# The last token tile before the experts: rows normalised by ScalarE, stored ahead of the third expert's weights, transposes inside the projection

## The diff under test

The last tile's rows are multiplied by ScalarE and no longer by GpSimd. Both of the tile's stores move from ScalarE's queue to SyncE's, in front of the third expert's w3; its w2 waits until the first gather has landed. The first four transposes move into the middle of the projection's second half, and the squares go ahead of the second copy of transposed rows. The two buffers for gathered rows are no longer cleared.

```diff
@@ filler
-        5: [("xnb", n - 1), ("xsq", n - 1)] * old + ...
+        5: [("xnb", n - 1), ("xsq", n - 1)][::-1 if n == NT else 1] * old + ...
@@ sync engine
             load_part(sp_, w1s[2], "w1", 2 * P, w1_in[2])
-            wait_full(sp_, ("o1", NT - 1))
+            wait_read(sp_, ("o1", NT - 1))
+            sp_.dma_start(O["y"][(NT - 1) * P:NT * P, :], xres).then_inc(x1_last, 16)
+            sp_.wait_ge(xn_ok, NT)
+            sp_.dma_start(xn_dram[(NT - 1) * P:NT * P, :], xn).then_inc(xn_last, 16)
             load_part(sp_, w3s[2], "w3", 2 * P, w3_in[2])
+            sp_.wait_ge(xe_in[0], 16)
             load_part(sp_, w2s[2], "w2", 2 * P, w2_in[2])
@@ tensor engine, step
                         if key == ("o1", NT - 1) and k == KD // 2:
                             ranks_ahead()
+                            step(("xna", NT - 1))
@@ tensor engine, loop over fillers
                     for key in filler(n, h):
-                        step(key)
+                        if key != ("xna", NT - 1):
+                            step(key)
@@ scalar engine
                     if (n, h) == (NT, 5):
-                        act.dma_start(O["y"][(NT - 1) * P:NT * P, :], xres).then_inc(x1_last, 16)
-                        act.wait_ge(xn_ok, NT)
-                        act.dma_start(xn_dram[(NT - 1) * P:NT * P, :], xn).then_inc(xn_last, 16)
+                        act.wait_ge(x1_sq, NT)
+                        act.wait_ge(x1_rs, NT)
+                        act.activation(xn, xres, ACT.Copy, scale=rs_x).then_inc(xn_ok, 1)
@@ gpsimd, xsq
                     rsqrt(rs_x, st_x, 1.0, x1_rs, n + 1)
-                    pool.tensor_tensor(xn, xres, rs_x.to_broadcast([P, D]), ALU.mult).then_inc(xn_ok, 1)
+                    if n < NT - 1:
+                        pool.tensor_tensor(xn, xres, rs_x.to_broadcast([P, D]), ALU.mult).then_inc(xn_ok, 1)
@@ gpsimd, ahead of the gathers
             wait_full(pool, ("lg", NT - 1))
-            for s in range(2):
-                pool.memset(xe[s], 0.0).then_inc(xe_clear, 1)
...
             for s in range(2):
-                pool.wait_ge(xe_clear, s + 1)
                 fetch(s, EB, slot_out[0:EB, s:s + 1], xe_in[s])
```

More of the change, by code:

```diff
@@ L228, in filler @@
         4: [("xna", n - 1)] * old + [("ia", n), ("na", n)] * now,
-        5: [("xnb", n - 1), ("xsq", n - 1)] * old + [("ib", n), ("nb", n)] * now + [("qTa", n + 1), ("qTb", n + 1)] * nxt
+        5: [("xnb", n - 1), ("xsq", n - 1)][::-1 if n == NT else 1] * old + [("ib", n), ("nb", n)] * now + [("qTa", n + 1), ("qTb", n + 1)] * nxt
            + [("cqT", n + 2)] * (n + 2 < NT),
@@ L488, in build @@
         w1_in, w3_in, w2_in = [[sem(f"expert_{w}_{i}_in") for i in range(SETS + 1)] for w in ("w1", "w3", "w2")]
-        xe_clear = sem("xe_cleared")
         xe_in = [sem(f"xe{i}_in") for i in range(2)]
```

## The program it belongs to

```python
z = rms_norm(x, g_attn) @ w_in
mix = concat([mla(z), mlstm(z)])
x = x + mix @ w_out                          # (1) residual rows
h = rms_norm(x, g_ffn)                       # (2) normalised rows
expert, gate = hier_route(h)                 # best group of 4, two best of its 8 experts
y = x
for each token, for each of its two experts e:
    y += gate * ((silu(h @ w1[e]) * (h @ w3[e])) @ w2[e])
```

## Where the time went without the edit

| what | value |
|---|---|
| time, median of 3 runs | 1364.0 us (1362.51 to 1366.79) |
| the profiled execution's own time | 1368.84 us |
| its span in the trace | 1367.1 us |
| granted TensorE clock, mean | 0.979 |
| busy share: TensorE, VectorE, ScalarE, GpSimd | 92%, 31%, 24%, 17% |
| moved by the DMA engines | 278.48 MB |
| store of a tile's normalised rows (512 KB), issue to landing: tile before the last | 2.9 us |
| first transposes of gathered rows on TensorE begin | 781.63 us |

### Its profile

The page is one execution under the profiler, slowest core; times in us unless marked ns, Lnnn a source line. Parts: engine busy times, 40 slices in busy tenths (PEclk is TensorE's granted clock), DMA queues, the critical chain, the costliest instruction groups (busy, mean ns, idle before and its releaser), DMA issues.

```text
span 1367.1 us, 37883 instructions
## 1 busy us (share of the span) xinstructions
PE 1252.5 (92%) x16358; PEld 940.5 (69%) x16358; DVE 429.6 (31%) x893; ACT 332.5 (24%) x771; POOL 226.6 (17%) x318
## 2 busy tenths in 40 slices
PE   4999999998999999999998599999999888889894
PEld 2554444446565676666666498999899788888894
DVE  2422412025554464464435631111121111111110
ACT  3431111034444454544443000000000000000000
POOL 1220010103322222211201211111111111111111
PEclk9999999999999999999999799999999999999998
DMA  8611111141201210201126749999999999999992
GB/s 333 236 54 39 70 63 40 45 164 55 79 16 63 79 63 17 79 30 43 70 78 264 315 141 344 359 370 379 371 369 383 381 378 379 383 382 381 383 381 89
DMA packets 44433, 278.48 MB, mean 204 GB/s; under 512 B 9832, under 2 KB 14952, under 8 KB 31548
## 3 DMA queue, kind: packets, MB, share of 16 engines
q1 hardware_dynamic: 36368, 253.75, 47.9%
q0 software_dynamic: 6400, 17.84, 5.5%
q10 hardware_dynamic: 1584, 5.77, 1.2%
HBM read 251.01 MB, written 30.48 MB: 206 GB/s over the span
## 4 chain that ended last, share of the span: by engine, by line
PE 66%; DMA 20%; issue 6%; DVE 2%; ACT 2%; POOL 2%; SPq 1%; POOLq 0%; ACTq 0%; DVEq 0%
DMA arena<-in_w 18%; PE psum L1029 17%; PE psum L1092 15%; PE psum L932 7%; PE psum L1118 6%; PE psum L975 5%; PE psum L1007 3%; PE psum L987 2%; PE psum L806 2%; PE psum L877 2%; PE psum L821 2%; PE psum L1128 1%; PE psum L1083 1%; POOL small L1490 1%; PE psum L918 1%
## 5 line engine op out<-in xcount | busy, mean ns | idle before, releaser
L1092 PE MATMUL psum<-arena 128*64 128x80 f32 (+1 forms) x8192 | 316.1, 238 | 18.7 <-DMA arena<-in_w 15.1
L1092 PEld LDWEIGHTS psum<-arena 128*64 128x64 f32 x8192 | 304.5, 137 | 30.2 <-DMA arena<-in_w 18.3
L1029 PE MATMUL psum<-arena 128*128 128x512 f32 (+1 forms) x576 | 240.6, 576 | 1.7 <-DMA arena<-in_w_in 1.7
L1029 PEld LDWEIGHTS psum<-arena 128*128 128x128 f32 x576 | 108.9, 191 | 125.0 <-issue 124.5
L1118 PE MATMUL psum<-arena 128*64 128x80 f32 (+1 forms) x4096 | 157.6, 238 | 25.8 <-DMA arena<-in_w 20.9
L1118 PEld LDWEIGHTS psum<-arena 128*64 128x64 f32 x4096 | 152.7, 138 | 29.1 <-issue 16.7
L1447 ACT ACTIVATE arena<-psum,slot_gate 96x1024 f32<-96x1024 f32 x32 | 35.5, 1110 | 391.1 <-PE psum L1128 391.1
L932 PE MATMUL psum<-arena 128*128 128x512 f32 x288 | 127.0, 594 | 1.8 <-DVE arena L1923 1.0
L932 PEld LDWEIGHTS psum<-arena 128*128 128x128 f32 x288 | 53.3, 190 | 63.2 <-issue 61.6
L1376 ACT ACTIVATE arena<-psum 16x128 f32<-16x128 f32 (+4 forms) x172 | 57.5, 398 | 128.0 <-PE psum L987 128.0
L1488 POOL TENSOR_SCALAR small<-small 128x2 f32<-128x2 f32 (+4 forms) x44 | 9.5, 216 | 454.5 <-DVE small L1671 163.9
(11 more groups left out here) (232 smaller groups left out, 1256.2 us busy)
## 6 DMA issues: line engine op xcount, KB each, us to landing
arena<-in_w SPq DMA_DIRECT2D x96, 2048.0 KB, 25.5
z_rows<-arena SPq DMA_DIRECT2D x27, 256.0 KB, 2.0
arena<-z_rows SPq DMA_DIRECT2D x9, 768.0 KB, 5.5
arena<-in_w_in SPq DMA_DIRECT2D x3, 2048.0 KB, 21.0
arena<-in_x_rows ACTq DMA_DIRECT2D x9, 512.0 KB, 4.4
arena<-in_xT_rows SPq DMA_DIRECT2D x9, 512.0 KB, 13.8
arena<-in_x_rows SPq DMA_DIRECT2D x9, 512.0 KB, 6.3
arena<-in_w_out SPq DMA_DIRECT2D x1, 4096.0 KB, 14.6
```

The costliest lines, as they stand in the source:

```text
L1029: ins = pe.matmul(o[:, 0:w], xT[n][:, k, :], w_in[:, at_ + k * w:at_ + (k + 1) * w], start=(k == 0), stop=(k == KD - 1))
L1092: ins = pe.matmul(o[c:c + CT, j * EB:j * EB + rows], w[:, k, j * P + c:j * P + c + CT], x[:, k, 0:rows], start=(k == 0), stop=(k == KD - 1))
```

## Timing with the edit

New time over old: 0.9978, so close to no change.

| | before | after |
|---|---|---|
| time, median of 20 runs each | 1366.1 us (1362.51 to 1369.97) | 1363.56 us (1360.74 to 1367.26) |
| ratio, 95% interval | | 0.9978 [0.9968, 0.9988], 3.0 us (1.6 to 4.4) |
| the profiled execution's own time, its span | 1368.84, 1367.1 us | 1362.47, 1360.7 us |

The kernel became faster, by about 0.2%. The first median of before, 1364.0 us, came from three runs; twenty put it 2.1 us higher.

A forecast was written before the change was run, and what follows sets the result against it. The prediction took the last tile's hand-over to the experts as the bound: its store, then VectorE's routing chain. About 5 us gained at the gather and kept to the end gave 1359.0 us, range 1355.0 to 1364.0.

The forecast's parts named there:

- The store stops being the last wait and lands by about 767 us: Last tile's hand-over to the experts: with the third expert's loads behind it, the store lands by about 767, not 775.96.
- VectorE's routing chain loses the 2.0 us in which GpSimd held it up: Ahead of the slot table: dropping both GpSimd jobs gives back 1.2 + 0.8 = 2.0 us on two small VectorE operations.
- The logits come when they did: Projection's end: early transposes and squares delay it by about half a microsecond and save about as much behind it.
- The gain at the gather is about 5 us: First experts' gather: old store landing minus the new slot-table time, 775.96 - (772.85 + 0.19 - 2.0), about 5 us.
- Nothing absorbs it from there: From the gather on: later loads wait for TensorE to release buffers, so the gain of about 5 us is kept.
- The stream of weights starts and ends as much earlier: Experts' weight loads, at a DMA share of 1.01 for most of the rest: start and end 5 us earlier.
- The gather runs into the third expert's weights: Rival at the first gather: it takes 11.85 instead of 4.44 us, giving 7 us back; no separate chance given.

## Afterwards

### Why the prediction was right on the way and too large in size

Measured: 0.9978 of the time before, 3.0 us (1.6 to 4.4), and 3.3 us in a second series. Forecast: 5.0 us, from 1364.0 to 1359.0. The main cause of the gain is that the last tile's normalised rows are no longer stored behind 4 MB of weights: the store lands in 4.7 us instead of 11.9, so the first experts' rows are gathered 4.9 us earlier. With only the old order of transfers put back (stores behind the weights, on ScalarE's queue), the store took 11.8 us again and the kernel 1.0003 of the time before. The order alone is worth 2.9 of the 4.9 us; the other 2.0 come from VectorE's shorter routing chain, which counts once the store is out of the way.

- *The store stops being the last wait and lands by about 767 us.* Held: 766.3, ahead of the slot table at 769.0.
- *VectorE's routing chain loses the 2.0 us in which GpSimd held it up.* Held: the table comes 2.03 us earlier, counted from the matmuls that rank the earlier tokens. With GpSimd's two jobs put back alone, the two operations took 1.39 and 0.97 us again, table and gather came 2.0 us later, and the gain was 1.9 us (0 to 3.8). The Trainium skill, "SBUF — State Buffer", section "Who interferes with whom", has VectorE and GpSimd share a pair of ports to the on-chip memory SBUF under an exclusive lock, for which a VectorE instruction with two inputs in SBUF contends with a GpSimd instruction that reads SBUF. The trace agrees: before, GpSimd's multiplication ran from 762.18 to 764.07, and the two-input VectorE operation begun at 762.70 ended at 764.09.
- *The logits come when they did.* Held: 9.15 us after the rank matmuls, 9.16 before.
- *The gain at the gather is about 5 us.* Held: its start moved by 4.90 us.
- *Nothing absorbs it from there.* This step failed, and at the first thing behind it. The gather was put into the sum at its old 4.44 us. It took 5.36, so that the first transposes came 3.98 us earlier and not 4.9. Before, VectorE sorted the experts while GpSimd still waited for the store; with that wait gone, GpSimd prepares the gather while the sort runs, and its part took 2.12 us instead of 1.26. With the sort moved behind the first transposes the gather took 4.42 us, the transposes came 4.91 us earlier and the gain was 5.1 us (3.0 to 7.1), the forecast one, though this interval overlaps that of the changed kernel. Weights on the DMA engines are not the reason: with GpSimd's two jobs put back none moved when the gather began, and beside the sort it took 5.43 us.
- *The stream of weights starts and ends as much earlier.* Nothing speaks against it, but it isn't shown to 1 us: from the first transposes to the end it is 585.47 us before, 584.83 and 584.95 in two executions of the changed kernel, and 582.11 to 585.60 over four of its variants.
- *The gather runs into the third expert's weights* (the way to the other side, with 1366 us). It did not: in the changed kernel the first of the two loads was all but in while GpSimd prepared the gather (770.27 to 772.39; DMA share 0.10 from 770.78 to 772.28), and the second is held until it has landed. With the second not held the gather took 5.24 us, but there the slot table came 1.6 us later and the weights had landed when the rows moved, so what the hold is worth stays open.
- The level was off as well: 1364.0 us, the median of three runs, was the start of the sum, and twenty runs have 1366.1. Of the 4.6 us between 1359.0 and 1363.56, 2.1 are this.

What stays open is the last 1 us, between 4.0 at the first transposes and 3.0 to 3.3 in the medians. Both intervals hold 4.0, so there may be nothing to explain. A candidate is TensorE's clock: in two variants of the changed kernel (old order of transfers; second load not held) the 32 matmuls behind the logits, which make the earlier tiles' share of the slot table, ran at a granted clock of 0.50 and took 7.07 us, and the slot table came 1.6 us late. In the kernel before they had 4.06 us of idle time behind them, so that a longer run cost nothing there. In the two profiles of the changed kernel they took 6.04 and 5.61 us and delayed nothing; how often the longer run comes is not known. Another is the stream of weights, as said above.

### What to carry to other kernels

When a wait is taken away, look at what ran in its shadow: an engine that was free by the time the wait ended (here VectorE, sorting) may now run beside the step that follows, and that step may grow (here GpSimd's part of the gather by 0.86 us). Put a store that others wait for ahead of bulk loads that nobody needs yet. Count the gain of a hand-over at the last event of it, not at the first that moves, and start the sum from as many runs as the size of the change asks for: 5 us of 1364 is less than the spread of single runs (7 us).

### What the runs showed of the hardware that was not expected

- A gather issued by GpSimd took 2.12 to 2.13 us of its time instead of 1.26 when a two-input VectorE pass over 1024 elements per partition had started 0.22 to 0.24 us before it, in all five executions in which the sort stood ahead of the gather and the slot table was the last wait. Likewise GpSimd's small operation for the inverse root took 0.99 us in the changed kernel, beside VectorE's one-hot rows, instead of 0.19 before.
- With eight matmuls more in TensorE's straight code, 760 us into the program, the kernel took 20.8 us more, and in the profiled execution 20.0 us arose in the experts' stage behind: 84 packets of instructions instead of 57, and in 460 us of that stage 49.5 us of TensorE's waits that are put down to issue instead of 6.4, while the 34.9 us of waits for weights were gone and the granted clock was lower. The Trainium skill, "Runtime: NRT & Kernel Launch", section "Instruction fetch mechanics", says that a taken branch whose target isn't in the current window makes a fetch that the engine waits for. The trace fits this (more packets, and waits behind which nothing else stands), but no run shows that these waits are fetches.
- TensorE's granted clock fell from 1.00 to 0.50 (2.4 to 1.2 GHz) behind the matmuls that rank the earlier tokens, at different points in executions of the same TensorE instructions: counted from these matmuls, in the 1.5 us from 7.5 us on with the second load not held (mean 0.68), from 9.0 on in the changed kernel (0.78), from 13.5 on with the sort moved, which acts later (0.86). In the changed kernel the engine had been busy for 7.97 of the 9.00 us before that. And with the old order of transfers the clock stayed at 0.50 from 764.40 to 771.50 us, with TensorE busy for all of these 7.10 us.
